# A hybrid mixer layer on one core: input projections halved around small matmuls, every high part of w_in resident, a four-piece ring

## What was changed

All high parts of w_in stay on chip (the last group no longer goes through the ring twice), so a chunk has 28 pieces, and the ring has four slots instead of five. The room comes from buffers that now share memory (pT with em, zeros with aT, ones_gk a broadcast column). The order of the groups becomes k, q, o, qkg, v, vg, gg. Transposes of k and q go to bank 4, so that banks 0 and 1 are free earlier. The projections of o, qkg and vg are split into halves, with the broadcasts, the k-transposes and score matmuls, two groups of level matmuls, or the misc matmuls between or around the halves. The store of y stands one step later in the queue, behind the chunk's last piece and the first of the next; the load of x is issued at step 13 instead of 4. On VectorE the kw product moves behind the level products. The diff is cut to its core.

```diff
@@ -46,8 +46,8 @@

-G_Q, G_QKG, G_O, G_V_, G_VG, G_GG = 1, 2, 3, 4, 5, 6
-W_COLUMNS = [C_QK + M_WIDTH, C_QK, C_QG, C_O, C_V, C_VG, C_GG]
+G_Q, G_O, G_QKG, G_V_, G_VG, G_GG = 1, 2, 3, 4, 5, 6
+W_COLUMNS = [C_QK + M_WIDTH, C_QK, C_O, C_QG, C_V, C_VG, C_GG]
 W = 512
 QUARTERS = [2, 3, 0, 1]
 QUARTER = 2 * W
@@ -55,19 +55,14 @@

 def lo_entry(g, pos):

-    return 4 * g + pos if g < G_GG else [25, 27, 28, 29][pos]
-
-
-def hi_entry(g, pos):
-
-    return [24, 26][pos] if g == G_GG and pos < 2 else None
-
-
-ENTRIES, RING_W = 30, 5
+    return 4 * g + pos
+
+
+ENTRIES, RING_W = 28, 4
 PER_SLOT = ENTRIES // RING_W
 STAGES = 4
 PIECES = 4 * len(W_COLUMNS)
-HI_WORDS = 6 * KT * W + 4 * W
+HI_WORDS = 7 * KT * W
 REGION = HI_WORDS + RING_W * QUARTER + 2 * KT * MISC

 LN_QK = math.log(M_DIM ** -0.5 / 4)
@@ -164,10 +159,6 @@
         misc_hi, misc_lo = [w_views[n].rearrange("p (k n) -> p k n", k=KT) for n in ("w_misc_hi", "w_misc_lo")]

         def hi_w(g, pos, i):
-
-            e = hi_entry(g, pos)
-            if e is not None:
-                return ring[:, e % RING_W, i * W:(i + 1) * W]
             col = g * KT * W + (2 * QUARTERS[pos] + i) * W
             return w_views["w_in_hi"][:, col:col + W]

@@ -212,7 +203,7 @@
         cols = sb("cols", [P, 3 * M_HEADS])
         dec = sb("dec", [P, M_HEADS])
         em = sb("em", [P, M_HEADS, P])
-        pT = sb("pT", [P, M_HEADS, P])
+        pT = em
         qs_kw = sb("qs_kw", [P, 2 * M_HEADS, P])
         qs, kw = qs_kw[:, 0:M_HEADS, :], qs_kw[:, M_HEADS:, :]
         c_st = sb("c_state", [P, M_HEADS, M_DIM + 1])
@@ -237,10 +228,11 @@
         ms8 = sb("ms8", [P, M_HEADS + G_HEADS])
         rs8 = sb("rs8", [P, M_HEADS + G_HEADS])

-        cmask, zeros = sb("cmask", [P, P]), sb("zeros", [P, P])
+        cmask, zeros = sb("cmask", [P, P]), aT[:, 0, :]
         lmask = sb("lmask", [P, len(LEVELS) + 1, P], U8)
         sel = sb("sel", [M_HEADS, M_HEADS, P], F32R)
-        ones_gk = sb("ones_gk", [P, P])
+        one_col = sb("one_col", [P, 1])
+        ones_gk = one_col[:, :].to_broadcast([P, P])
         y = acc[:, :, :].rearrange("p a b -> p (a b)")
         yT = cth
         lmask_f = em[:, 0, :]
@@ -341,9 +333,7 @@
                              w_rows[:, k:k + 2, W_COLUMNS[g]:W_COLUMNS[g] + W]).then_inc(raw_loaded[s % STAGES], 16)

             def store_split(s):
-                for e in (hi_entry(*divmod(s, 4)), lo_entry(*divmod(s, 4))):
-                    if e is not None:
-                        sp.dma_start(t["w_split"][e], ring[:, e % RING_W, :].bitcast(F32)).then_inc(ring_stored[e % RING_W], 16)
+                sp.dma_start(t["w_split"][s], ring[:, s % RING_W, :].bitcast(F32)).then_inc(ring_stored[s % RING_W], 16)

             def load_split(m, e):
                 slot, i = e % RING_W, e // RING_W
...
@@ -383,10 +373,10 @@
                     return
                 two_on = not (isinstance(c, int) and c + 2 >= CHUNKS)
                 for e in range(ENTRIES):
-                    if e == 4 and two_on:
+                    if e == 13 and two_on:
                         sp.wait_ge(x_ss, c + 2)
                         sp.dma_start(x_in[:, :], at(t["x"], c + 1)).then_inc(x_loaded, 16)
-                    if e == lo_entry(G_VG, 3) + 1:
+                    if e == lo_entry(G_GG, 1):
                         store_yT()
                     if e + RING_W < ENTRIES:
                         load_split(c + 1, e + RING_W)
...
@@ -543,12 +529,12 @@

             def out_k(m):
                 act.wait_ge(k_T, m + 1)
-                nc.scalar.activation(conv_in[:, 4:8, CONV_K - 1:], bank[1][:, :].rearrange("p (a b) -> p a b", a=4),
+                nc.scalar.activation(conv_in[:, 4:8, CONV_K - 1:], bank[4][:, :].rearrange("p (a b) -> p a b", a=4),
                                      ACT.Copy).then_inc(k_out, 1)

             def out_q(m):
                 act.wait_ge(q_T, m + 1)
-                nc.scalar.activation(conv_in[:, 0:4, CONV_K - 1:], bank[0][:, :].rearrange("p (a b) -> p a b", a=4),
+                nc.scalar.activation(conv_in[:, 0:4, CONV_K - 1:], bank[4][:, :].rearrange("p (a b) -> p a b", a=4),
                                      ACT.Copy).then_inc(q_out, 1)

             def out_qkg(m, par):
...
@@ -647,12 +633,14 @@
                         link(e)
                 e.then_inc(eb_ready, 1)
                 if not last:
+                    out_k(c + 1)
                     out_zq(c + 1, nxt)
-                    out_k(c + 1)
-                    out_q(c + 1)
                 act.wait_ge(diff_ready, c + 1)
                 link(nc.scalar.activation(xl[:, :, :, :], xl[:, :, :, :], ACT.Abs))
                 nc.scalar.activation(xl[:, :, :, :], xl[:, :, :, :], ACT.Exp, scale=-1 / G_TAU).then_inc(ediff_ready, 1)
+                if not last:
+                    out_o(c + 1, nxt)
+                    out_q(c + 1)

                 act.wait_ge(em_in, c + 1)
                 act.wait_ge(cols_ready, c + 1)
@@ -678,7 +666,6 @@
                 if not last:
                     out_zqkg(c + 1, nxt)
                     out_qkg(c + 1, nxt)
-                    out_o(c + 1, nxt)
                 act.wait_ge(h_ready, c + 1)
                 nc.scalar.activation(sq, y[:, 0:M_WIDTH], ACT.Square).then_inc(sqm_ready, 1)
                 if not last:
@@ -722,31 +709,21 @@
             def project(m, g, dst, places=range(4)):

                 for pos in places:
-                    lo, hi = lo_entry(g, pos), hi_entry(g, pos)
+                    e = lo_entry(g, pos)
                     if isinstance(m, int) and m == 0:
-                        pe.wait_ge(lo_done, 4 * g + pos + 1)
+                        pe.wait_ge(lo_done, e + 1)
                     else:
-                        for e in (lo,) if hi is None else (hi, lo):
-                            pe.wait_ge(ring_loaded[e % RING_W], m * (16 * PER_SLOT) + 16 * (e // RING_W + 1 - PER_SLOT))
+                        pe.wait_ge(ring_loaded[e % RING_W], m * (16 * PER_SLOT) + 16 * (e // RING_W + 1 - PER_SLOT))
                     if g == 0 and pos % 2 == 0:
                         pe.wait_ge(xlo_ready, m * 2 + (1 + pos // 2))
                     for i in range(2):
                         k = 2 * QUARTERS[pos] + i
                         first, last = (pos, i) == (0, 0), (pos, i) == (3, 1)
-                        if hi is None:
-                            nc.tensor.matmul(dst, xhi[:, k, :], hi_w(g, pos, i), start=first, stop=False)
-                            mm = nc.tensor.matmul(dst, xhi[:, k, :], lo_w(g, pos, i), start=False, stop=False)
-                            if i == 1:
-                                mm.then_inc(ring_used[lo % RING_W], 1)
-                            mm = nc.tensor.matmul(dst, xlo[:, k, :], hi_w(g, pos, i), start=False, stop=last)
-                        else:
-                            nc.tensor.matmul(dst, xlo[:, k, :], hi_w(g, pos, i), start=first, stop=False)
-                            mm = nc.tensor.matmul(dst, xhi[:, k, :], hi_w(g, pos, i), start=False, stop=False)
-                            if i == 1:
-                                mm.then_inc(ring_used[hi % RING_W], 1)
-                            mm = nc.tensor.matmul(dst, xhi[:, k, :], lo_w(g, pos, i), start=False, stop=False)
-                            if i == 1:
-                                mm.then_inc(ring_used[lo % RING_W], 1)
+                        nc.tensor.matmul(dst, xhi[:, k, :], hi_w(g, pos, i), start=first, stop=False)
+                        mm = nc.tensor.matmul(dst, xhi[:, k, :], lo_w(g, pos, i), start=False, stop=False)
+                        if i == 1:
+                            mm.then_inc(ring_used[e % RING_W], 1)
+                        mm = nc.tensor.matmul(dst, xlo[:, k, :], hi_w(g, pos, i), start=False, stop=last)
                 return mm

             def z_T(b):
@@ -772,40 +749,31 @@

             def t_k(m):
                 pe.wait_ge(zk_out, m + 1)
-                z_T(1).then_inc(k_T, 1)
+                wait(pe, gates_x, m)
+                z_T(4).then_inc(k_T, 1)

             def t_q(m):
                 pe.wait_ge(zq_out, m + 1)
-                z_T(0).then_inc(q_T, 1)
-
-            def p_qkg(m):
-                pe.wait_ge(q_out, m + 1)
-                project(m, G_QKG, bank[0][:, :]).then_inc(qkg_ready, 1)
+                pe.wait_ge(k_out, m + 1)
+                z_T(4).then_inc(q_T, 1)
+
+            def p_o(m, places=range(4)):
+                mm = project(m, G_O, bank[1][:, :], places)
+                if 3 in places:
+                    mm.then_inc(o_ready, 1)
+
+            def p_qkg(m, places=range(4)):
+                mm = project(m, G_QKG, bank[0][:, :], places)
+                if 3 in places:
+                    mm.then_inc(qkg_ready, 1)

             def t_qkg(m):
                 pe.wait_ge(zqkg_out, m + 1)
                 z_T(0).then_inc(qkg_T, 1)

-            def p_o(m):
-                pe.wait_ge(k_out, m + 1)
```

(119 more changed lines are left out.)

## The computation

```python
def hybrid_mixer(xn, w_in, conv_w, conv_b, gate_b, m_norm_g, a_w2, a_b, g_norm_g, w_out):
    z = (xn @ w_in).astype(F32)
    qk_m, v_m, o_m, ig, fg, q_g, k_g, v_g, gate_g, code_g = jnp.split(z, ..., axis=-1)
    qk_m = jax.nn.silu(causal_depthwise_conv(qk_m, conv_w, conv_b))
    q_m, k_m = jnp.split(qk_m, 2, axis=-1)
    h_m = mlstm_heads(q_m, k_m * M_HEAD_DIM ** -0.5, v_m, ig + gate_b[0], log_sigmoid(fg + gate_b[1]))
    y_m = head_rmsnorm(h_m, m_norm_g) * jax.nn.sigmoid(o_m)
    la = jax.nn.log_sigmoid(code_g @ a_w2 + a_b) / G_TAU
    h_g = gla_heads(q_g * G_K_DIM ** -0.5, k_g, v_g, la)
    y_g = head_rmsnorm(h_g, g_norm_g) * jax.nn.silu(gate_g)
    return jnp.concatenate([y_m, y_g], axis=-1) @ w_out
```

## Where the time went without the edit

| | |
|---|---|
| time, median of 3 runs | 2179.18 us (2179.09 to 2182.27) |
| the profiled execution's own time | 2183.89 us |
| its span in the profile | 2182.1 us |
| TensorE busy | 1946.4 us (89%) |
| TensorE loading weights | 1571.9 us (72%) |
| VectorE busy | 931.2 us (43%) |
| ScalarE busy | 620.8 us (28%) |
| GpSimd busy | 273.9 us (13%) |
| mean granted TensorE clock | 0.911 |
| moved to and from device memory | 509.98 MB, mean 234 GB/s |
| loads of pieces (w_ring<-w_split_dram) | 480 of 512 KB, median 4.8 us from issue to landing |

### One profiled run, no edit

One profiled execution on the slowest core, in us unless ns is written; L12 is line 12 of the kernel. 1 busy time (PEld: TensorE's weight loads), 2 busy tenths in 40 slices (PEclk: granted clock), 3 DMA queues, 4 the chain that ended last, 5 costly groups with the idle time before them and its releaser, 6 DMA issues. The chain is left out here.

```text
span 2182.1 us, 29644 instructions
## 1 busy us (share of the span) xinstructions
PE 1946.4 (89%) x9858; PEld 1571.9 (72%) x9859; DVE 931.2 (43%) x2494; ACT 620.8 (28%) x1112; POOL 273.9 (13%) x411
## 2 busy tenths in 40 slices
PE   5799998989999999998989779997699999999990
PEld 4678777877787778777877568886677777777770
DVE  5635554555456545554555553334422222222223
ACT  5533442244234423342334252221011111111113
POOL 3000000000000000000000030001112222222224
PEclk9899989998999899989999879998599999999995
DMA  8966766676667666766676624444669987787748
GB/s 331 376 222 230 262 231 221 218 253 231 221 222 252 238 227 224 252 243 218 210 265 231 213 79 160 154 154 163 232 242 316 358 278 216 247 274 226 246 96 317
DMA packets 135945, 509.98 MB, mean 234 GB/s; under 512 B 18442, under 2 KB 20564, under 8 KB 123620
## 3 DMA queue, kind: packets, MB, share of 16 engines
q1 hardware_dynamic: 121508, 457.08, 57.7%
q0 software_dynamic: 14400, 52.44, 10.0%
HBM read 432.91 MB, written 76.55 MB: 233 GB/s over the span
## 5 line engine op out<-in xcount | busy, mean ns | idle before, releaser
L737 PE MATMUL bank<-w_in_hi,x_hi 128*128 128x512 f32 x884 | 395.3, 447 | 99.3 <-DMA w_ring<-w_split_dram 76.9
L738 PE MATMUL bank<-w_ring,x_hi 128*128 128x512 f32 x884 | 378.4, 428 | 0.0
L741 PE MATMUL bank<-w_in_hi,x_lo 128*128 128x512 f32 x884 | 375.3, 425 | 0.0
L1775 PE MATMUL bank<-region 128*128 x1536 | 342.6, 382 | 5.5 <-DVE region L1915 5.5
L1775 PEld LDWEIGHTS bank<-region 128*128 128x128 f32 x1536 | 294.0, 192 | 66.0 <-issue 28.1
L737 PEld LDWEIGHTS bank<-w_in_hi,x_hi 128*128 128x128 f32 x884 | 188.1, 213 | 150.6 <-DMA w_ring<-w_split_dram 84.3
L741 PEld LDWEIGHTS bank<-w_in_hi,x_lo 128*128 128x128 f32 x884 | 184.5, 209 | 47.0
L738 PEld LDWEIGHTS bank<-w_ring,x_hi 128*128 128x128 f32 x884 | 187.5, 212 | 40.6
L1799 PE MATMUL bank<-region,hidT 128*128 x376 | 173.7, 605 | 0.0
L1923 DVE TENSOR_TENSOR hid<-silu_gate,bank 128x256 f32<-128x256 f32 x48 | 20.2, 421 | 313.0 <-ACT silu_gate L1703 313.0
L464 POOL TENSOR_TENSOR rs<-ms,mhalf 128x8 f32<-128x8 f32 x17 | 28.0, 1647 | 865.0 <-DVE ms L1228 865.0
(11 more groups left out here) (315 smaller groups left out, 3048.0 us busy)
## 6 DMA issues: line engine op xcount, KB each, us to landing
w_ring<-w_split_dram SPq DMA_DIRECT2D x480, 512.0 KB, 4.8
region<-w_gate SPq DMA_DIRECT2D x32, 1024.0 KB, 5.0
region<-w_up SPq DMA_DIRECT2D x32, 1024.0 KB, 7.3
region<-w_down SPq DMA_DIRECT2D x32, 1024.0 KB, 11.9
w_split_dram<-w_ring SPq DMA_DIRECT2D x30, 512.0 KB, 8.0
yT_dram<-conv_tanh SPq DMA_DIRECT2D x17, 512.0 KB, 3.0
x_in<-x SPq DMA_DIRECT2D x16, 512.0 KB, 6.3
yT<-yT_dram SPq DMA_DIRECT2D x16, 512.0 KB, 4.3
```

What stands on the lines that cost most here:

```text
L737: nc.tensor.matmul(dst, xhi[:, k, :], hi_w(g, pos, i), start=first, stop=False)
L738: mm = nc.tensor.matmul(dst, xhi[:, k, :], lo_w(g, pos, i), start=False, stop=False)
L741: mm = nc.tensor.matmul(dst, xlo[:, k, :], hi_w(g, pos, i), start=False, stop=last)
L1775: mm = nc.tensor.matmul(bank[2 + p][:, i * D_EXPERT:(i + 1) * D_EXPERT], xT[p][:, k, :], w, start=(k == 0), stop=(k == KT - 1))
```

## A guess before measuring

TensorE sets the pace, its one large wait being for the ring. 109 us from wait and clock plus 25 us around misc make about 135 us; less 55 us kept back, 80 us, so 2100 us, range 2055 to 2165 us.

## On the chip

Change in run time: -2.4%.

The kernel after takes 2126.8 us (median of 4 runs, 2125.37 to 2131.44) where the kernel before took 2180.69 us beside it: a ratio of 0.9757, 95% interval 0.9739 to 0.9775, so 2.4% faster. Its profiled run took 2131.44 us, with a span of 2129.7 us.

A forecast was written before the change was run, and what follows sets the result against it.

The forecast's parts named there:

- The wait that bounds the mixer: Ahead of the last projection's last quarter, TensorE waits for a piece queued behind the store of y; 4.7 us a chunk recoverable.
- What the store costs there: In the chunk's queue of pieces, the moved store still takes its turn; part of about 2 us a chunk kept back.
- The clock behind the ring wait: After TensorE's wait for a piece, granted clock is 0.61; with the stretch before, about 2.1 us a chunk lost.
- 25 us from the misc matmuls set between halves: After the 24 small misc matmuls, eight large ones run slow, losing 1.6 us; 25 us to be given back over 16 chunks.
- What the ring of four and the longer stretch give back: Over ten successive pieces with one slot fewer, about 2 us a chunk kept back, plus 1 us for small matmuls.
- The fear that the ring would run dry again and again: Ten pieces at some 280 GB/s outlast TensorE's 13.9 us; 8 us lost a chunk, about 2200 us; chance of slower 0.12.

## Afterwards

### Why the prediction was right in direction and large parts of its sum were not

The main cause of the gain is the place of the store of y in SyncE's queue. In the kernel before the store stood ahead of the last piece of its chunk, and since SyncE works through its queue in program order, all later loads stood still until ScalarE had written y: in the chunk looked at, nothing was issued from 510.4 to 517.0 us and no transfer ran from about 514.6 to 517.7 us. Moving the store two steps later in the kernel before, and nothing else, took it from 2184.55 to 2108.32 us (a ratio of 0.9675, 95% interval 0.9633 to 0.9718). The whole change reached 0.9757 (0.9739 to 0.9775); with its store put back ahead of the last piece it took 2186.7 us, a ratio of 1.0024.

Step by step:

- **The wait that bounds the mixer: right.** The prediction named the wait for the last quarter's piece, 65.9 us in 300 to 1240 us, and the store ahead of that piece as its cause. With only the store moved these waits were 24.3 us (23.1 + 1.2), in its fastest run.
- **What the store costs there: the mechanism was half right.** The prediction named the place, but spoke only of the store's own transfer, which takes its turn. It is the wait ahead of the transfer that costs. The queue stood at the store for 76.1 us in 12 waits of up to 6.4 us in the kernel before; the transfer takes 3.0 us from issue to landing. The row for this was in the trace before: the copy of y on ScalarE starts 5.1 us after the transposes of y (510.5 to 515.6 us), behind the logarithms of the next chunk and a table load of 1.28 us. With the store issued by ScalarE, so that the pieces never wait for y but the same bytes move, the kernel took 2100.54 us (0.9647) instead of 2126.8 (0.9757), 24 us less by the ratios. The Trainium skill, "DMA: Bandwidth & Descriptors", section "Issuing engines are not separate DMA queues", says that DMAs started by different engines run on the same 16 DMA engines and interleave, so that spreading them saves only the time to issue them, usually a small one. That the store then took 5.5 us from issue to landing and not 3.0 agrees with shared transfers; the 24 us that were won do not agree with a small saving, and the measurement decides: what went is a wait on a semaphore that stood ahead of the loads.
- **The clock behind the ring wait, 2.1 us a chunk: right in kind.** Behind the 2.67 us wait after the change the granted clock was 0.64 in 513 to 517 us, 12 large matmuls in 4 us. The Trainium skill, "TensorE: Matmul & The Clock Gate", section "HAM oscillation — how this bites in real kernels", tells of a kernel in which TensorE waits for a DMA at every tile of work and goes on at half clock each time. The kernel before agrees: waits of 4.3 to 5.2 us, and the low clock (half of full speed) with them in 15 of 15 chunks, the first and the last left out. For shorter waits it does not always hold. With the whole change the waits were 1.8 to 2.7 us and the low clock came in 15 of 15 chunks; with only the store moved they were 1.2 to 2.5 us and it came in 3 of 15.
- **25 us from the misc matmuls set between halves: this term did not come.** The prediction read the low clock behind the 24 short misc matmuls in one chunk, took them for its cause, and took halving the projection around them for the cure. The low clock does stand there in 13 of 15 chunks before, 3.6 us a chunk, and with the whole change in 6 of 15, 1.4 us. But the halves do not do it: with o, qkg and vg undivided and misc ahead of all of vg it was 0.9 us there, and the kernel took 2128.72 us (0.9754), beside 0.9757. And it bought no time: with all of TensorE's order as before and only the transfers changed there were 4.3 us behind misc, but less behind the ring wait (1.1 us, where the whole change has 3.4), the same 6.6 us a chunk in all, and 2119.37 us (0.9719). Nor do the short matmuls bring the low clock each time. With only the store moved it stood behind them in 9 of 15 chunks. Here is one where it did not and the next chunk, where it did, the last misc matmul first, then the large ones, 0.23 us and 0.43 us apart:

```profile
340.57 0.26 PE L818 MATMUL bank<-w_misc_hi,x_lo 128*128 128x24 f32 x1
340.68 0.48 PE L737 MATMUL bank<-w_in_hi,x_hi 128*128 128x512 f32 x1
341.00 0.40 PE L738 MATMUL bank<-w_ring,x_hi 128*128 128x512 f32 x1
341.23 0.40 PE L741 MATMUL bank<-w_in_hi,x_lo 128*128 128x512 f32 x1
```

```profile
408.60 0.37 PE L818 MATMUL bank<-w_misc_hi,x_lo 128*128 128x24 f32 x1
408.81 0.77 PE L737 MATMUL bank<-w_in_hi,x_hi 128*128 128x512 f32 x1
409.39 0.63 PE L738 MATMUL bank<-w_ring,x_hi 128*128 128x512 f32 x1
409.81 0.63 PE L741 MATMUL bank<-w_in_hi,x_lo 128*128 128x512 f32 x1
```

- **What the ring of four and the longer stretch give back: about right as a sum.** The prediction kept back 55 us of the 135 us that it thought possible, though its 3 us a chunk make 48 us in 16 chunks. That left 80 us, of which 25 us are the misc term and 55 us all the rest; the chunks after the first gave 60.8 us. The fear that the ring would run dry again and again at 280 to 301 GB/s came true in small part: after the change 261 and 284 GB/s were moved in 517 to 521 and 521 to 524 us, and TensorE waited 0.46 us there beside the 2.67 us at the store; in 524 to 528 us 375 GB/s were moved at full clock. Fewer pieces (28 for 30) and the high parts on chip brought no gain that can be seen: with 30 pieces and five slots and the store moved, the ring waits were 24.3 us in 300 to 1200 us; with 28 pieces, four slots and the store moved, in the same order of TensorE, 27.4 us.
- **The first chunk: missed.** The prediction had no term for it. It took 8.6 us more: zeros share memory with aT, VectorE waits for their stores (11.2 us), and TensorE for VectorE (13.2 us). TensorE's new order has a share in it: in the old order, with a wait of 9.9 us for the same stores, the first chunk was only 2.6 us longer. With these stores issued earlier and all else as changed, the kernel took 2118.15 us (0.9703), and the first chunk ended 11.8 us sooner. This wait is most of why the whole change (2126.8 us) is slower than its one line (2108.32 us).

So 2100 us was forecast and 2126.8 us came: the gain was 53.9 us where 80 were expected. The chunks after the first gave 60.8 us of the 80, since the 25 us around the misc matmuls did not come and the rest gave a little more than its 55 us; the first chunk then took 8.6 us back. That the rest came out near its 55 us is in part luck: with the whole change the queue still stood at the store for 44.6 us in 14 waits, of which the prediction knew nothing, and taking that away gave 24 us.

Still open is why chunks of one kernel with nearly the same idle time differ in their time at the low clock (below), what in the new order makes the low clock behind the misc matmuls rarer, and whether the new order would help if the queue never stood still: the store issued by ScalarE was tried only with the new order.

### What to carry to other kernels

In an in-order DMA queue, count not only the bytes of a store but how long it waits for its data, since every load behind it waits too: put it behind the loads that are needed before its data can be ready, or on another engine's queue. Before a large change is credited, run its smallest edit alone; here one line gave more than the whole. When buffers are made to share memory, look for the one-time waits that this adds; here one of 11.2 us was a fifth of what the whole change gained.

### What the runs showed of the hardware

The same program runs its chunks at different speeds. With only the transfer part of the change the steady chunks took 65.5 to 70.7 us. Two successive stretches, of one chunk each to within a microsecond, have the same work, but the granted clock differs (PE, PEld, DVE, ACT, POOL, clock, DMA share, GB/s):

```profile
216.00:282.00 66.00, 62.61 (x374) 51.02 (x373) 37.94 (x122) 25.45 (x47) 2.57 (x4) 1.00 0.70 241
282.00:352.00 70.00, 67.54 (x368) 55.44 (x367) 37.68 (x121) 24.75 (x47) 2.57 (x4) 0.90 0.64 226
```

The first of the two took 65.5 us with 3.4 us idle and nothing at the low clock, the second 70.3 us with 2.5 us idle and 13.7 us at the low clock. Less idle time did not mean a better clock there. Nor does the length of the ring wait decide: with no projection halved its longest in each chunk was 1.83 to 2.13 us, with only the transfer part of the change 1.65 to 2.42 us, and the low clock came with it in 13 of 15 chunks in the first kernel and in 5 of 15 in the second. The faster variants also spread more from run to run, 2094.43 to 2123.68 us with only the store moved and 2125.37 to 2131.44 us with the whole change; that the clock is the reason is not shown.

A queue that issues transfers in program order passes the wait of one of them on to all behind it. With the store of y ahead of the last piece of its chunk, and waiting for its data, nothing was issued from 510.4 to 517.0 us, and 0 GB/s were moved from about 514.6 to 517.7 us.
